# A dense weight piece whose low part overwrites the loaded piece, rings of four and three, and one expert load moved into the last mixing stage

**Profiler page.** One profiled execution on the slowest core, in us unless ns is written; L12 is line 12 of the kernel. 1 busy time (PEld: TensorE's weight loads), 2 busy tenths in 40 slices (PEclk: granted clock), 3 DMA queues, 4 the chain that ended last, 5 costly groups with the idle time before them and its releaser, 6 DMA issues.

```text
span 1575.9 us, 25855 instructions
## 1 busy us (share of the span) xinstructions
PE 1412.2 (90%) x10318; PEld 1117.4 (71%) x10318; DVE 891.4 (57%) x1227; ACT 613.8 (39%) x817; POOL 33.0 (2%) x69
## 2 busy tenths in 40 slices
PE   8999999999999999999999999999886666666666
PEld 7888888888888888877788888778653434333333
DVE  5777688577776777765457776777621121121121
ACT  6443465563445543466654344664211001000000
POOL 4000000000000000000010000010000000000000
PEclk9999999999999999999999999999999889989889
DMA  7565543456565555554456556557999999999996
GB/s 239 198 209 191 188 160 134 134 169 218 172 209 164 188 196 197 167 177 142 134 150 214 196 166 211 161 171 271 396 400 427 428 428 428 430 428 429 428 428 291
DMA packets 149044, 396.67 MB, mean 252 GB/s; under 512 B 8003, under 2 KB 106387, under 8 KB 136704
## 3 DMA queue, kind: packets, MB, share of 16 engines
q1 hardware_dynamic: 147424, 392.20, 66.9%
q0 software_dynamic: 1440, 3.72, 1.0%
q10 hardware_dynamic: 128, 0.03, 0.0%
HBM read 393.83 MB, written 1.05 MB: 251 GB/s over the span
## 4 chain that ended last, share of the span: by engine, by line
PE 75%; DMA 19%; DVE 4%; ACT 2%; issue 1%; SPq 0%; ACTq 0%; DVEq 0%; POOL 0%; POOLq 0%
DMA pair_ring<-in_w_exp_up 19%; PE psum L557 17%; PE psum L258 12%; PE psum L260 12%; PE psum L259 12%; PE psum L563 9%; PE psum L2342 6%; PE psum L1024 1%; DVE low L253 1%; PE psum L2369 1%; PE psum L1435 1%; DVE hT L445 1%; ACT hT L435 0%; PE psum L2380 0%; PE psum L424 0%
## 5 line engine op out<-in xcount | busy, mean ns | idle before, releaser
L253 DVE TENSOR_TENSOR low<-raw,high 128x2048 fp32r<-128x2048 f32 x179 | 409.6, 2291 | 193.6 <-ACT high L249 193.1
L249 ACT ACTIVATE high<-raw 128x2048 fp32r<-128x2048 f32 x179 | 341.2, 1910 | 125.1 <-PE psum L563 90.2
L557 PE MATMUL psum<-hT,high 128*128 128x512 f32 x1152 | 288.0, 392 | 0.1
L557 PEld LDWEIGHTS psum<-hT,high 128*128 128x128 f32 x1152 | 209.3, 189 | 39.3 <-DVE low L253 0.4
L2342 PE MATMUL psum<-pair_ring,gain 128*32 128x256 f32 x1984 | 140.2, 445 | 96.1 <-DMA pair_ring<-in_w_exp_up 96.1
L258 PE MATMUL psum<-high,hT 128*128 128x512 f32 x496 | 200.1, 403 | 6.9 <-DVE low L253 4.5
L260 PE MATMUL psum<-high,hT 128*128 128x512 f32 x496 | 194.5, 392 | 0.0
L259 PE MATMUL psum<-low,hT 128*128 128x512 f32 x496 | 193.9, 391 | 0.0
L2342 PEld LDWEIGHTS psum<-pair_ring,gain 128*32 128x32 f32 x1984 | 77.4, 128 | 158.4 <-issue 134.6
L563 PEld LDWEIGHTS psum<-hT,low 128*128 128x128 f32 x1152 | 157.1, 190 | 11.2
L563 PE MATMUL psum<-hT,low 128*128 128x256 f32 x1152 | 160.6, 282 | 0.0
(11 more groups left out here) (356 smaller groups left out, 1452.5 us busy)
## 6 DMA issues: line engine op xcount, KB each, us to landing
pair_ring<-in_w_exp_gate SPq DMA_DIRECT2D x31, 2048.0 KB, 18.9
pair_ring<-in_w_exp_up SPq DMA_DIRECT2D x31, 2048.0 KB, 23.3
pair_ring<-in_w_exp_down SPq DMA_DIRECT2D x31, 2048.0 KB, 24.4
raw<-in_ffn_w_gate SPq DMA_DIRECT2D x88, 512.0 KB, 4.0
raw<-in_ffn_w_up SPq DMA_DIRECT2D x88, 512.0 KB, 5.0
raw<-in_ffn_w_down SPq DMA_DIRECT2D x88, 512.0 KB, 4.3
raw<-in_gla_w_in SPq DMA_DIRECT2D x24, 512.0 KB, 4.5
raw<-in_sb_w_in SPq DMA_DIRECT2D x24, 512.0 KB, 4.7
```

The source lines that it names most:

```text
L249: act.activation(high[:, p % RING, :], raw_of(p), ACT.Copy).then_inc(rounded, 1)
L253: dve.tensor_tensor(low[:, p % RING, :], raw_of(p), high[:, p % RING, :].bitcast(F32), ALU.subtract).then_inc(split, 1)
L557: pe.matmul(to.rearrange("p (o n) -> p o n", o=2), w_high, both_parts, start=kk == 0, stop=False, skip_group_check=True)
```

**Starting point.**

| what | value |
|---|---|
| profiled execution, span | 1575.9 us |
| TensorE matmul busy | 1412.2 us, 90% |
| chain that ended last | TensorE 75%, loads 19%, VectorE 4% |
| rounding of a piece, ScalarE, 179 times | 1910 ns each |
| split of a piece, VectorE, 179 times | 2291 ns each |
| gate and up load of an FFN piece, issue to landing | 4.0 and 5.0 us |
| one chunk (three pieces) in an FFN's loop, start to start | 16.6 us |
| TensorE's waits for a split (lines 253, 2617, 2621), sum | 6.7 us |
| TensorE's waits for an expert load, sum | 96.1 us |
| loads from 1200 to 1500 us | 428 to 429 GB/s, share 1.01 |

**Computes.**

```python
for i in range(2):                       # x: 256 x 1024
    x = x + 0.5 * swiglu(rmsnorm(x, g1[i]), w_gate, w_up, w_down)   # d_ff 2816
    h = rmsnorm(x, mix_norm[i])
    x = x + (gla_mixer if i == 0 else sb_mixer)(h, ...)
    x = x + 0.5 * swiglu(rmsnorm(x, g2[i]), ...)
h = rmsnorm(x, final_norm)               # the second block
mix = concat([short_conv(...), diff_attention(...)])   # from rms_norm(h) @ w_in
h = h + mix @ w_out
hn = rms_norm(h, ffn_norm_g)
comb = route(hn)                         # best group, then two of its 8 experts
y = sum over e: (silu(hn @ w_gate[e]) * (hn @ w_up[e]) * comb[:, e]) @ w_down[e]
return h + y
```

**Modification.** The low part is written over the loaded piece: `low` and `raw` become one ring of four pieces, `high` stays a ring of three. A piece's slot is now free for a load when TensorE has used its piece. The rings' lengths differ, so the FFN loops run over four chunks at a time, two rounds instead of eight. The memory that this frees holds expert load 8 (`early_pair`), which SyncE now issues between the last mixing stage's input weights and its output weights, with no wait of its own. In the ring of six, load 2 now lies over a slot of `high` and waits for the last use, where it waited for the last split; load 1 needs neither wait.

```diff
@@ -42,12 +42,16 @@
 SLOT = 2048
-RING = 3
+RING = 4
+HIGHS = 3
 FFN_PIECES = 3 * N_CHUNKS
+LOOP_CHUNKS = 4
+LOOPS = (N_CHUNKS - 3) // LOOP_CHUNKS
+LOOP_PIECES = 3 * LOOP_CHUNKS
 IN_CHUNKS = 6
@@ -107,8 +111,8 @@
         low = sb("low", [P, RING, SLOT], F32R)
-        high = sb("high", [P, RING, SLOT], F32R)
-        raw = sb("raw", [P, RING, SLOT])
+        raw = nc.alloc_sbuf_tensor_at("raw", [P, RING, SLOT], F32, offset=ring_at)
+        high = sb("high", [P, HIGHS, SLOT], F32R)
         scratch = sb("scratch", [P, SCRATCH])
@@ -123,6 +127,7 @@
         extra_pairs = nc.alloc_sbuf_tensor_at("extra_pairs", [P, 2, PAIR], F32, offset=extra_at)
+        early_pair = sb("early_pair", [P, PAIR])
         x = sb("x", [P, TT, D])
@@ -234,23 +239,23 @@
         def landed_of(p, r):
-            return landed[p % RING], 32 * (p // RING + 1) + scales_with(r, 32)
+            return landed[p % RING], 32 * (p // RING + 1) + scales_with(r, 32 * LOOP_PIECES // RING)
             if p >= RING or not isinstance(r, int):
-                sp.wait_ge(split, p - RING + 1 + scales_with(r, 3))
+                sp.wait_ge(used, p - RING + 1 + scales_with(r, LOOP_PIECES))
             for dst, src in parts:
             act.wait_ge(*landed_of(p, r))
-            if p >= RING or not isinstance(r, int):
-                act.wait_ge(used, p - RING + 1 + scales_with(r, 3))
-            act.activation(high[:, p % RING, :], raw_of(p), ACT.Copy).then_inc(rounded, 1)
+            if p >= HIGHS or not isinstance(r, int):
+                act.wait_ge(used, p - HIGHS + 1 + scales_with(r, LOOP_PIECES))
+            act.activation(high[:, p % HIGHS, :], raw_of(p), ACT.Copy).then_inc(rounded, 1)
         def split_piece(dve, p, r=0):
-            dve.wait_ge(rounded, p + 1 + scales_with(r, 3))
-            dve.tensor_tensor(low[:, p % RING, :], raw_of(p), high[:, p % RING, :].bitcast(F32),
+            dve.wait_ge(rounded, p + 1 + scales_with(r, LOOP_PIECES))
+            dve.tensor_tensor(low[:, p % RING, :], raw_of(p), high[:, p % HIGHS, :].bitcast(F32),
                               ALU.subtract).then_inc(split, 1)
@@ -296,10 +301,18 @@
                     after_first()
-            with sp.Fori(0, N_CHUNKS - 1) as c:
+            def chunk(c, m):
+                at = b + 3 * m
+                first = scales_with(c, LOOP_CHUNKS) + m
                 for half in range(2):
-                    piece_loads(sp, b + 2 + half, c, gate_up_parts(b + 2 + half, w_gate, w_up, half, (c + 1) * CHUNK))
-                piece_loads(sp, b + 4, c, down_parts(b + 4, w_down, c * CHUNK))
+                    piece_loads(sp, at + 2 + half, c, gate_up_parts(at + 2 + half, w_gate, w_up, half, (first + 1) * CHUNK))
+                piece_loads(sp, at + 4, c, down_parts(at + 4, w_down, first * CHUNK))
+
+            chunk(0, 0)
+            with sp.Fori(0, LOOPS) as c:
+                for m in range(1, 1 + LOOP_CHUNKS):
+                    chunk(c, m)
+            chunk(0, N_CHUNKS - 2)
             last = b + FFN_PIECES - 1
@@ -616,15 +629,15 @@
                     ins.then_inc(rows_of_roots, 1)
-                pe.wait_ge(split, b + at + 4 + scales_with(c, 3))
+                pe.wait_ge(split, b + at + 4 + scales_with(c, LOOP_PIECES))
                 gate_up_turned_pe(pe, b + at + 3, 1, 0).then_inc(gu_first, 1)
                         pe.wait_ge(gainT_set, 2)
-                pe.wait_ge(a_low, scales_with(c, 1) + (m + a_done + 1))
-                pe.wait_ge(split, b + at + 5 + scales_with(c, 3))
+                pe.wait_ge(a_low, scales_with(c, LOOP_CHUNKS) + (m + a_done + 1))
+                pe.wait_ge(split, b + at + 5 + scales_with(c, LOOP_PIECES))
                 for tt in range(TT):
@@ -641,8 +654,9 @@
             chunk(0, 0, start=True)
-            with pe.Fori(0, N_CHUNKS - 3) as c:
-                chunk(c, 1)
+            with pe.Fori(0, LOOPS) as c:
+                for m in range(1, 1 + LOOP_CHUNKS):
+                    chunk(c, m)
@@ -2030,8 +2048,7 @@
         area = Area()
-        area.take(PAIRS * PAIR - 3 * RING * SLOT)
-        late_pair = area.take(PAIR)
+        late_pair = early_pair[:, :]
         batch_x = gain[:, 0, :].rearrange("p (k n) -> p k n", n=P)
@@ -2262,14 +2279,11 @@
             sp.wait_ge(h_ready, H_AT["mix"] + 1)
-            for i in (PAIRS + 1, PAIRS + 2):
-                pair_load(sp, i, 0, i // 3)
+            pair_load(sp, PAIRS + 1, 0, (PAIRS + 1) // 3)
             sp.wait_ge(h_ready, H_AT["n8"])
             for i in range(PAIRS):
-                if i == 1:
-                    sp.wait_ge(split, MOE)
-                elif i == 3:
+                if i == 2:
                     sp.wait_ge(used, MOE)
@@ -2497,6 +2511,7 @@
             in_loads(sp, "mix_in")
+            pair_load(sp, PAIRS + 2, 0, (PAIRS + 2) // 3)
             out_loads(sp, "mix_out")
...
```

More of the change, by code:

```diff
@@ L285, in four_k @@
         def four_k(buf, p):
-            return buf[:, p % RING, :].rearrange("p (k n) -> p k n", k=4)
+            return buf[:, p % (HIGHS if buf is high else RING), :].rearrange("p (k n) -> p k n", k=4)
         def two_k(buf, p):
-            return buf[:, p % RING, :].rearrange("p (k n) -> p k n", k=2)
+            return buf[:, p % (HIGHS if buf is high else RING), :].rearrange("p (k n) -> p k n", k=2)
         def ffn_loads(sp, i, after_first=lambda: None):
@@ L603, in chunk @@
                 at = 3 * m
-                pe.wait_ge(split, b + at + 3 + scales_with(c, 3))
+                pe.wait_ge(split, b + at + 3 + scales_with(c, LOOP_PIECES))
                 for n in (1, 0) if m == 0 else (0, 1):
                     if m:
-                        pe.wait_ge(block_summed, scales_with(c, 2) + (BLOCKS * i + 2 * (m - 1) + n + 1))
+                        pe.wait_ge(block_summed, scales_with(c, 2 * LOOP_CHUNKS) + (BLOCKS * i + 2 * (m - 1) + n + 1))
                     elif n == 0:
@@ L716, in ffn_act @@
             round_piece(act, b + 4)
[L717 to L726, removed]
+            with act.Fori(0, LOOPS) as c:
+                for m in range(LOOP_CHUNKS):
+                    at = b + 3 * m
+                    number = c * (2 * LOOP_CHUNKS) + (BLOCKS * i + 2 * m + 1)
+                    round_piece(act, at + 5, c)
+                    for n in range(2):
+                        block_silu_act(n, number)
+                    round_piece(act, at + 6, c)
+                    act.wait_ge(used, c * LOOP_PIECES + (at + 5))
+                    for n in range(2):
+                        block_high_act(n, number)
+                    round_piece(act, at + 7, c)
             aside()
@@ L798, in ffn_dve @@
             dve.wait_ge(roots_spread, i + 1)
[L799 to L813, removed]
+            with dve.Fori(0, LOOPS) as c:
+                for m in range(LOOP_CHUNKS):
+                    at = b + 3 * m
+                    number = c * (2 * LOOP_CHUNKS) + (BLOCKS * i + 2 * m + 1)
+                    split_piece(dve, at + 5, c)
+                    block_sum(0, gu_first, c * LOOP_CHUNKS + (done + m + 2), c * LOOP_CHUNKS + (a_done + m + 1))
+                    block_add(0, number)
+                    block_norm(0, number)
+                    block_sum(1, used, c * LOOP_PIECES + (at + 4), None)
+                    block_add(1, number)
+                    block_norm(1, number)
+                    for n in range(2):
+                        block_gate(n, number)
+                    split_piece(dve, at + 6, c)
+                    for n in range(2):
+                        block_low(n, number)
+                    split_piece(dve, at + 7, c)
             aside()
```

**After the run.** The edit cost 0.57% of the run time.

The changed kernel took 1587.41 us, median of four runs (1586.75 to 1587.75); the kernel before took 1577.9 us beside it, median of four (1577.44 to 1582.16). The ratio is 1.0057, interval 1.0043 to 1.0070: 0.57% slower, where no change was forecast and the range ended at 1581.5 us. The profiled execution's span is 1586.0 us against 1575.9 us, 10.1 us more. Line 254 is now the rounding, 258 the split, 570 and 576 the gate and up products.

The account below looks back on a forecast made before the run. TensorE was taken to bound the dense stages; expert loads wait for TensorE at first and set the pace only later, to the end. Dense part 0 us and moved load 0 us gave 1577.9 us, range 1573.5 to 1581.5.

Parts of the forecast that it names:

- dense part: 0 us: Dense stages: TensorE bounds them, pieces land at most perhaps 0.3 us late, hidden before TensorE needs them; 0 us.
- The way to slower: Last mixing stage: early 2 MB ahead of output weights delays a pre-convolution split up to 4.9 us; about 1582 us, chance 0.17.
- The experts' part: Experts: nine loads in memory before and after, next loads wait for TensorE; moved load's 4.9 us go into idle time, 0 us.

**Why the prediction was wrong.**

The kernel became 0.57% slower (1587.41 against 1577.9 us). The prediction was no change, 1577.9 us, with 1573.5 to 1581.5 us as its range.

**Main cause.** Expert load 8, 2 MB, is issued ahead of the output weights of the last mixing stage, while the new ring frees a slot for that stage's first output piece only at 1061.76 us (before: 1051.79). The piece's 1 MB load then took 10.4 us. ScalarE rounds pieces in program order among its other work, so it stood 4.6 us, and with it the copy of transposed attention weights that TensorE needed: TensorE stopped for 4.7 us. With load 8 put back to its old time, and everything else of the change kept, the load took at most 6.1 us, TensorE's wait was 0.5 us, and the ratio fell from 1.0057 to 1.0019: about 6.0 us of the loss. The Trainium skill, "DMA: Bandwidth & Descriptors", section "Queues, rings and completion order", says that each DMA engine takes descriptors of one ring in order and goes round between queues; the trace agrees as far as it shows, since the piece's load behind the expert load took 10.4 us and without it at most 6.1 us. With the old rings and the first 1 MB of expert load 7 at the same place, the kernel took as long as before (ratio 1.0000), so the late slot and the load ahead act together; a whole 2 MB load with the old rings was not run.

**The step that failed: "dense part: 0 us".** In place of 0 us, the last split of the dense part started 8.23 us later, 6.3 us of it lost in the last mixing stage. The term was worked out from an FFN chunk: a load lands 5.5 us after its release, a piece takes 5.5 us on TensorE, and TensorE takes up the piece about 6 us after its split can be done. For the FFNs that was right: behind the first FFN the splits were as late as at the kernel's start (0.47 and 0.51 us), from the first mixing stage to the end of the last FFN their lag did not grow (1.96 us at both), and TensorE's waits for splits hardly changed (6.7 us in sum before, 6.8 after). It was then carried over to the mixing stages, where two things differ. Loads share the DMA engines with the convolution's shifted copies and, after the change, with the expert load, so 5.5 us became 10.4. And between roundings ScalarE and VectorE do the attention's work, in order, so that a late piece holds up copies and normalizations which TensorE needs at once, long before it needs the piece itself: the late piece's split was done at about 1077 us, its own product started at 1092.31. The slack up to the piece's own product was not the slack that counted.

**The way to slower was named, but priced low and given too small a chance.** The prediction said that the 2 MB ahead of the output weights could hold up a split before the convolution, by up to 4.9 us, and gave 1582 us and a chance of 0.17 for slower. The place was right. The path was another, ScalarE's copy and not the convolution, and while the stop itself, 4.7 us, kept within the bound of 4.9 us, the bound left out what followed it. The matmuls behind the 4.7 us wait ran at half clock (granted 0.50 from 1076 to 1078 us), and the stage as a whole lost 8.23 - 1.97 = 6.3 us. The Trainium skill, "TensorE: Matmul & The Clock Gate", section "HAM oscillation — how this bites in real kernels", says that gaps in TensorE's work let its clock fall, so that what follows a wait starts at half rate; the window behind the 4.7 us wait agrees (granted 0.50), while waits of 1.9 us were followed by 0.50 in one run and by 1.00 in two others. In the first experts TensorE was again at half clock for longer than before: the down products of the first expert took 3.64 us instead of 3.00, and the gate and up products of the second 4.38 instead of 3.45, 1.6 us together. That this follows from the stop is not shown: with load 8 late, and a wait of at most 0.8 us in place of the stop, these down products took 3.54 us in one run and 3.64 in another.

**The rings cost the rest, about 0.2%, as far as it is shown.** With load 8 late, the ratio is still 1.0019 (1.0006 to 1.0031). Two parts of it are seen in the trace of that run: the kernel's fourth piece, now loaded without a wait, made the first split 0.4 us later, which a wait for the first split undid (0.04 us); and an input-weight piece of the last mixing stage, released by use, landed at 1017.75 us, for which TensorE waited 1.85 us behind a normalization. No run undid this second part alone; that it is the ring's is read from the trace. In the trace of the changed kernel itself the same wait (1.2 us) was offset, because ahead of it TensorE escaped a half-clock stretch that the kernel before had. With the start mended as well the ratio was 1.0007 (0.9998 to 1.0017), which the intervals do not tell apart from 1.0019.

**The experts' part was right.** The prediction said that the early load would gain nothing, since nine loads have landed before the first slot comes free. Issued early but behind the first output piece, load 8 gave a ratio of 1.0022, the same as issued late (1.0019), and from the start of the last split to the end the early load saved nothing: 481.8 us in the changed kernel and 481.6 us behind the first piece, 480.4 and 481.7 us in two runs with load 8 late, 480.0 us before. In the changed kernel the issue after the first free slot came at 1137.72 instead of 1129.48 us, 8.24 us later, just as much as the dense part was, and just ahead of it the loads had nearly run out (DMA share 0.31 from 1137.0 to 1137.5 us). TensorE's waits for an expert load came to 95.5 us in sum, against 96.1 before.

**What to carry to other kernels.**

Before a buffer is to be freed later (by its last use instead of by its copy), look for the stage where the engine that refills it does other work in between: there a late load holds up all that stands behind it in that engine's program, and the slack to count is that of the work behind, not of the piece. A prefetch put into a quiet stage is first checked at its other end: if the memory is full and its readers idle when it would pay off, it brings nothing and only lengthens the loads behind it. A wait on TensorE can cost more than itself: what followed the 4.7 us wait ran at half clock, and the stage lost 6.3 us. Behind shorter waits (1.9 us) this was so in one run of three.

**What was not expected of the hardware.**

A half-clock stretch came and went with the same sequence of matmuls. In the first mixing stage, windows of the changed kernel and of the one before:

```profile
219.00:221.00 2.00, 2.00 (x12) 2.00 (x10) 1.59 (x4) 1.94 (x4) 0.00 (x0) 0.50 0.00 0
```

```profile
219.00:221.00 2.00, 2.00 (x19) 2.00 (x18) 1.59 (x4) 1.97 (x2) 0.00 (x0) 1.00 0.99 363
```

TensorE is listed as busy throughout both, but it got 12 matmuls done instead of 19, and this cost 1.96 - 0.47 = 1.5 us. The run with load 8 behind the first piece had the stretch too (granted 0.50), the one with load 8 late did not (1.00), though all of them started within 0.7 us of each other. What decides it stays open. The unchanged kernel itself took 1576.93 to 1582.39 us in 31 runs beside the experiments, so a difference of one such stretch between two single traces is not by itself the effect of a change.
